# Hybrid decoder layer on eight cores: new order of the first loads, a fourth mixer-weight slot, and unequal halves of the last tile

**Trace summary.** How to read it: one execution, slowest core, us unless ns; L and a number is a source line. 1 busy time by engine, 2 the same in 40 slices (tenths; PEclk the granted TensorE clock), 3 DMA queues, 4 the chain that set the end, 5 groups by cost and what they waited for, 6 DMA issues and landing times.

```text
span 1229.1 us, 17857 instructions; the slowest of 8 cores (1219.3 to 1229.1 us)
## 1 busy us (share of the span) xinstructions
PE 1190.6 (97%) x6474; PEld 591.8 (48%) x6474; DVE 529.4 (43%) x915; ACT 428.7 (35%) x567; POOL 187.8 (15%) x216
## 2 busy tenths in 40 slices
PE   7899999999999999999999999999999999999996
PEld 4456666655534444444444444444444444444445
DVE  3422332244437753275543377542755422242145
ACT  3311011124456532457223565324573122212313
POOL 0011000000101431114300024311143000000000
PEclk9899999999999999999999999999999999999998
DMA  7478444432345346634354434467344344564444
GB/s 167 92 128 193 92 69 69 74 71 50 65 78 82 63 72 114 117 65 79 66 89 82 86 69 71 76 105 120 67 71 76 61 83 69 94 124 82 76 117 137
DMA packets 36644, 109.46 MB, mean 89 GB/s; under 512 B 4048, under 2 KB 10704, under 8 KB 36560
## 3 DMA queue, kind: packets, MB, share of 16 engines
q0 software_dynamic: 23504, 90.55, 43.7%
q1 hardware_dynamic: 11824, 17.21, 4.5%
q10 hardware_dynamic: 1232, 0.56, 0.2%
HBM read 190.45 MB, written 8.39 MB: 162 GB/s over the span
## 4 chain that ended last, share of the span: by engine, by line
PE 88%; DMA 4%; DVE 3%; ACT 2%; issue 2%; POOL 0%; ACTq 0%; DVEq 0%; SPq 0%; POOLq 0%
PE psf L584 24%; PE psf L588 24%; PE psf L608 23%; PE psm L791 4%; PE psm L702 2%; PE psm L725 2%; PE psm L636 2%; PE psm L714 2%; DVE pc_sb L1065 1%; DMA wm_sb<-win 1%; DVE x_sb L958 1%; DMA wf_sb<-wup 1%; PE ps_s L739 1%; PE psm L754 1%; PE psm L766 1%
## 5 line engine op out<-in xcount | busy, mean ns | idle before, releaser
L584 PE MATMUL psf<-h_sb,wf_sb 128*128 128x512 bf16 (+1 forms) x1488 | 328.7, 364 | 0.0
L588 PE MATMUL psf<-h_sb,wf_sb 128*128 128x512 bf16 (+1 forms) x1488 | 328.5, 364 | 0.0
L608 PE MATMUL psf<-a_sb,wf_sb 128*128 128x512 bf16 (+2 forms) x1606 | 313.4, 353 | 2.0 <-DVE x_sb L988 2.0
L979 DVE TENSOR_TENSOR a_sb<-silu_sb,psf 128x512 bf16<-128x512 bf16 (+1 forms) x198 | 127.3, 643 | 418.4 <-PE psf L588 325.1
L860 ACT ACTIVATE silu_sb<-psf 128x512 bf16<-128x512 f32 (+1 forms) x198 | 111.1, 561 | 341.5 <-PE psf L584 335.4
L608 PEld LDWEIGHTS psf<-a_sb,wf_sb 128*128 128x128 bf16 x1606 | 156.1, 98 | 147.6 <-issue 3.6
L588 PEld LDWEIGHTS psf<-h_sb,wf_sb 128*128 128x128 bf16 x1488 | 145.6, 98 | 152.5
L584 PEld LDWEIGHTS psf<-h_sb,wf_sb 128*128 128x128 bf16 x1488 | 142.7, 98 | 145.3 <-issue 3.0
L988 DVE SCALAR_TENSOR_TENSOR x_sb<-psf,x_sb 128x512 f32<-128x512 f32 (+1 forms) x152 | 91.1, 604 | 148.5 <-PE psf L608 148.2
L479 POOL DMA_DIRECT2D wf_sb<-wup x85 | 45.8, 538 | 502.7 <-PE psf L588 318.8
L860 ACT ACT_TABLE_LOAD x45 | 57.7, 1283 | 97.4 <-PE psf L584 91.1
(11 more groups left out here) (100 smaller groups left out, 813.7 us busy)
## 6 DMA issues: line engine op xcount, KB each, us to landing
wf_sb<-wup POOLq DMA_DIRECT2D x85, 512.0 KB, 5.2
wf_sb<-wdn POOLq DMA_DIRECT2D x31, 704.0 KB, 6.7
wm_sb<-win POOLq DMA_DIRECT2D x24, 512.0 KB, 6.3
wm_sb<-wout POOLq DMA_DIRECT2D x16, 512.0 KB, 5.9
outT<-x_sb SPq DMA_DIRECT2D x24, 256.0 KB, 4.9
x_sb<-xT SPq DMA_DIRECT2D x2, 2048.0 KB, 18.1
x_sb<-xT SPq DMA_DIRECT2D x8, 384.0 KB, 5.8
outT<-x_sb SPq DMA_DIRECT2D x16, 128.0 KB, 1.9
```

The costliest lines, as they stand in the source:

```text
L584: m = pe.h.matmul(pg[:, 0:n], w[:, 0, d, :], h_sb[:, d, c0:c0 + n], start=d == 0, stop=d == 7)
L588: m = pe.h.matmul(pu[:, 0:n], w[:, 1, d, :], h_sb[:, d, c0:c0 + n], start=d == 0, stop=d == 7)
L608: m = pe.h.matmul(po[:, 0:n], w[:, l, k * 128:(k + 1) * 128], a_sb[:, l, c0:c0 + n], start=l == 0, stop=l == 10)
L979: dve.h.tensor_tensor(a_sb[:, lf % 11, c0:c0 + n], silu_sb[:, g % 2, 0:n], BANK["up", g][:, 0:n], ALU.mult).then_inc(d_a, 1)
```

**Timings so far.**

- median of 3 runs: 1231.81 us
- profiled execution: 1230.66 us, span of its slowest core 1229.1 us
- TensorE busy: 1190.6 us (97%), 6474 products
- VectorE, ScalarE, GpSimd busy: 43%, 35%, 15%
- chain that ended last: TensorE 88%, DMA 4%, VectorE 3%, ScalarE 2%, issue 2%

**Computes.**

```python
x = x + 0.5 * swiglu(rmsnorm(x, ffn1_norm_g), ffn1_w_gate, ffn1_w_up, ffn1_w_down)   # D_FF 2816
h = rmsnorm(x, mix_norm_g)
q, k, v, zg = split(h @ w_in + b_in)
y = concat([rmsnorm(sliding_window_sink_attention(q, k, v, sinks)),    # window 128
            rmsnorm(chunked_spatial_gating(gelu(zg)))])                # chunks of 128
x = x + (y @ w_out + b_out)
x = x + 0.5 * swiglu(rmsnorm(x, ffn2_norm_g), ffn2_w_gate, ffn2_w_up, ffn2_w_down)
return rmsnorm(x, final_norm_g)                                        # x: 2 x 8192 x 1024, float32
```

**Patch.** The halo moves from the front of a0 to the back of a2, so that a0 and a1 are 384 contiguous tokens and only a2 is read and scaled in two pieces. The gates of the first loads are new: half of a1 is requested as soon as a0 has landed, the other half when the first unit has; a2 follows a1; third and fourth unit wait for parts of a1, the others for parts of a2. The order of the first 15 up groups changes: a0 takes one unit before a1's statistics are begun, and the norms of a1 and a2 are interleaved with products. wm_sb has four slots where it had three, and seven up units are loaded ahead where it was six. The norm of the first tile ahead of the second feed-forward block has its steps spread over seven groups in place of five. The last tile is cut at 384 and 128 tokens in place of 256 and 256, and the scaling of the final norm is issued two rows at a time between the updates of the down products. There are fewer filler products.

```diff
--- before.py
+++ after.py
@@ -14,17 +14,18 @@
 EPS = 1e-6
 NT = 2176
 G1, GM, G2, GF, BA, BO, GA, GG, LG, LB, NCV = 0, 8, 16, 24, 32, 41, 49, 53, 57, 61, 65
-NWF, NWM = 3, 3
-NFIRST = 6
-WARM = (28, 6, 6, 6, 20)
+NWF, NWM = 3, 4
+NFIRST = NWF + NWM
+WARM = (22, 3, 3, 3, 18)
 
 
 TILE = {"h": (0, 128), 0: (128, 512), 1: (640, 512), 2: (1152, 512), 3: (1664, 512),
-        "a0": (0, 384), "a1": (384, 384), "a2": (768, 384), "3a": (1664, 256), "3b": (1920, 256)}
+        "a0": (128, 384), "a1": (512, 384), "a2": (896, 384), "3a": (1664, 384), "3b": (2048, 128)}
+
 
 PASS_FFN = [0, 0, 1, 1]
 PASS_TILES = [["a0", "a1", "a2"], [2, 3], [0, 1], [2, 3]]
-PASS_COL = [0, 1152, 128, 1152]
+PASS_COL = [128, 1152, 128, 1152]
 
 
 class Queue:
@@ -64,13 +65,11 @@
             slots[at[name]].append(step)
 
 
-def norm_steps(slots, key, at):
-
-    slots[at] += [("sq", key, 0)]
-    slots[at + 1] += [("st", key, 0), ("sq", key, 1)]
-    slots[at + 2] += [("st", key, 1), ("rs", key)]
-    slots[at + 3] += [("ap", key, 0)]
-    slots[at + 4] += [("ap", key, 1)]
+def norm_steps(slots, key, at, lags=(0, 1, 2, 3, 4)):
+
+    for lag, steps in zip(lags, ([("sq", key, 0)], [("st", key, 0), ("sq", key, 1)], [("st", key, 1), ("rs", key)],
+                                 [("ap", key, 0)], [("ap", key, 1)]), strict=True):
+        slots[at + lag] += steps
 
 
 def mixer_slots(p, t0, t1):
@@ -97,7 +96,7 @@
     for at, step in ((39, ("q", t1, 0)), (40, ("q", t1, 1)), (41, ("u", t1, 0)), (42, ("u", t1, 1))):
         slots[at].append(step)
     attention(slots, t1, 1)
-    norm_steps(slots, ("n2", t0), 60)
+    norm_steps(slots, ("n2", t0), 60, (0, 2, 4, 5, 6))
     slots[69] += [("wo", t1, dm) for dm in range(4)]
     slots[70] += [("wo", t1, dm) for dm in range(4, 8)]
     norm_steps(slots, ("n2", t1), 71)
@@ -106,8 +105,9 @@
 
 def whole_norm(key):
     n = len(NORM_PARTS(key))
+    products = [[("ap", key, i, 4)] for i in range(4)] if n == 2 else [[("ap", key)]]
     return ([[("sq", key, 0)]] + [[("st", key, i), ("sq", key, i + 1)] for i in range(n - 1)]
-            + [[("st", key, n - 1), ("rs", key)], [("ap", key)]])
+            + [[("st", key, n - 1), ("rs", key)]] + products)
 
 
 def NORM_PARTS(key):
@@ -138,6 +138,8 @@
 
 def AP_ROWS(step):
 
+    if len(step) == 4:
+        return range(8 * step[2] // step[3], 8 * (step[2] + 1) // step[3])
     return range(8) if len(step) == 2 else range(4 * step[2], 4 * step[2] + 4)
 
 
@@ -165,9 +167,16 @@
     first = ffn_groups(0, 0)
     by_tile = {t: [g for g in first if g[3] == t] for t in PASS_TILES[0]}
     a0, a1, a2 = (by_tile[t] for t in PASS_TILES[0])
-    order += flat(whole_norm(("n1", "a0"))) + a0[:3]
-    order += flat(whole_norm(("n1", "a1"))) + a0[3:4] + a1[:3]
-    order += a0[4:5] + a1[3:4] + flat(whole_norm(("n1", "a2"))) + a1[4:5] + a2[:5]
+    def halves(key):
+        return ([("sq", key, r) for r in range(4)],
+                [("st", key, r) for r in range(4)] + [("sq", key, r) for r in range(4, 8)],
+                [("st", key, r) for r in range(4, 8)] + [("rs", key), ("ap", key)])
+
+    order += flat(whole_norm(("n1", "a0"))) + a0[:1]
+    sq1, sq2, st2 = halves(("n1", "a1"))
+    order += sq1 + a0[1:2] + sq2 + st2 + a1[:2] + a0[2:3] + a1[2:3]
+    sq1, sq2, st2 = halves(("n1", "a2"))
+    order += sq1 + a0[3:4] + sq2 + a1[3:4] + st2 + a0[4:5] + a1[4:5] + a2[:5]
     order += first[15:]
     order += down_groups(0, 0) + [("bp",)] + ffn_groups(0, 1)
     order += woven(down_groups(0, 1), whole_norm(("n1", 2)) + whole_norm(("n1", 3)))
@@ -180,10 +189,23 @@
     order += woven(ffn_groups(3, 0) + down_groups(3, 0) + ffn_groups(3, 1),
                    whole_norm(("nf", 0)) + whole_norm(("nf", 1)))
     order += [("dn", 3, 1, dm, 2) for dm in range(8)]
-    order += woven([("dn", 3, 1, dm, "3a") for dm in range(8)], whole_norm(("nf", 2)))
-    tail = whole_norm(("nf", "3a"))
-    order += woven([("dn", 3, 1, dm, "3b") for dm in range(8)], tail)
-    order += flat(whole_norm(("nf", "3b")))
+
+    two, a, b = ("nf", 2), ("nf", "3a"), ("nf", "3b")
+    beside = {"3a": [[("sq", two, 0)], [("st", two, 0), ("sq", two, 1)], [("st", two, 1), ("rs", two)],
+                     [("sq", a, 0), ("sq", a, 1)],
+                     [("ap", two, 0, 4), ("st", a, 0), ("st", a, 1), ("sq", a, 2), ("sq", a, 3)],
+                     [("ap", two, 1, 4), ("st", a, 2), ("st", a, 3), ("sq", a, 4)],
+                     [("ap", two, 2, 4), ("st", a, 4), ("sq", a, 5)],
+                     [("ap", two, 3, 4), ("st", a, 5), ("sq", a, 6)]],
+              "3b": [[("st", a, 6), ("sq", a, 7)], [], [("st", a, 7), ("rs", a), ("sq", b, 0)],
+                     [("sq", b, 1)], [("st", b, 0), ("sq", b, 2), ("ap", a, 0, 4)],
+                     [("st", b, 1), ("sq", b, 3), ("ap", a, 1, 4)], [("st", b, 2), ("sq", b, 4)],
+                     [("st", b, 3), ("sq", b, 5)]]}
+    for t in ("3a", "3b"):
+        for dm in range(8):
+            order += beside[t][dm] + [("dn", 3, 1, dm, t)]
+    order += [("st", b, 4), ("sq", b, 6), ("st", b, 5), ("sq", b, 7), ("ap", a, 2, 4), ("st", b, 6), ("st", b, 7),
+              ("rs", b), ("ap", a, 3, 4), ("ap", b)]
     return order
 
 
@@ -336,9 +358,9 @@
         most = []
         for step in ORDER:
             if step[0] == "dn" and step[1] == p and step[2] == second:
-                f0, m = TILE[step[4]]
-                if f0 < e0 + n and e0 < f0 + m:
-                    most.append((step[3], NO[step]))
+                for f0, m in ((896, 256), (0, 128)) if step[4] == "a2" else (TILE[step[4]],):
+                    if f0 < e0 + n and e0 < f0 + m:
+                        most.append((step[3], NO[step]))
         return [max(c for d, c in most if d == r) for r in range(8)]
 
     X_READY = {}
@@ -389,7 +411,7 @@
         else:
             free_at = [PLACE[held["m", i]] if ("m", i) in held else -1 for i in range(NWM)]
             if u[0] == "wz":
-                first = min((0, 1), key=lambda i: max(free_at[i:i + 2]))
+                first = min(range(NWM - 1), key=lambda i: max(free_at[i:i + 2]))
                 places = [("m", first), ("m", first + 1)]
             else:
                 places = [("m", min(range(NWM), key=lambda i: free_at[i]))]
@@ -409,12 +431,11 @@
     def x_pieces(t):
 
         e0, n = TILE[t]
+        if t == "a2":
+            return [(0, 256, x_sb[:, :, 768:1024]), (256, 384, xh)]
         if e0 >= 128:
             return [(0, n, x_sb[:, :, e0 - 128:e0 - 128 + n])]
-        out = [(0, 128, xh)]
-        if n > 128:
-            out.append((128, n, x_sb[:, :, 0:n - 128]))
-        return out
+        return [(0, 128, xh)]
 
     def LANDED_AT(u):
         (ring, s), count = LANDED[u][0]
@@ -422,15 +443,22 @@
 
 
     def program_sp(sp):
+        def rows(t, i, e0, n):
+            sp.h.dma_start(out=x_sb[:, 2 * i:2 * i + 2, e0 - 128:e0 - 128 + n],
+                           in_=xTv[:, 2 * i:2 * i + 2, e0:e0 + n]).then_inc(x_in[f"{t}_{i}"], 16)
+
         for i in range(4):
-            sp.h.dma_start(out=x_sb[:, 2 * i:2 * i + 2, 0:256],
-                           in_=xTv[:, 2 * i:2 * i + 2, 128:384]).then_inc(x_in[f"a0_{i}"], 16)
-        for t in ("a1", "a2"):
-            e0, n = TILE[t]
-            sp.wait_ge(*LANDED_AT(("wu", 0, 1 if t == "a1" else 4)))
-            for i in range(4):
-                sp.h.dma_start(out=x_sb[:, 2 * i:2 * i + 2, e0 - 128:e0 - 128 + n],
-                               in_=xTv[:, 2 * i:2 * i + 2, e0:e0 + n]).then_inc(x_in[f"{t}_{i}"], 16)
+            rows("a0", i, *TILE["a0"])
+        for i in range(4):
+            if i == 0:
+                sp.wait_ge(x_in["a0_3"], 16)
+            if i == 2:
+                sp.wait_ge(*LANDED_AT(("wu", 0, 0)))
+            rows("a1", i, *TILE["a1"])
+        sp.wait_ge(x_in["a1_3"], 16)
+        for i in range(4):
+            rows("a2", i, 896, 256)
+            sp.h.dma_start(out=xh[:, 2 * i:2 * i + 2, :], in_=xTv[:, 2 * i:2 * i + 2, 0:128]).then_inc(x_in[f"a2_{i}"], 16)
         sp.wait_ge(p_up, 15)
         sp.h.dma_start(out=bp_sb[:, :, :], in_=bsrep_d).then_inc(c_bp, 16)
         sp.h.dma_start(out=far_sb[:, :], in_=far_d).then_inc(c_far, 16)
@@ -510,8 +538,8 @@
         firsts = [l for l in LOADS if l[0] < 0 and l[2][0] == "wu"]
         early = [l for l in LOADS if l[0] < 0 and l[2][0] != "wu"]
         later = [l for l in LOADS if l[0] >= 0]
-        gate = {0: (x_in["a0_0"], 32), 1: (x_in["a0_2"], 32), 2: (x_in["a0_3"], 32), 3: (x_in["a1_1"], 16),
-                4: (x_in["a1_3"], 16), 5: (x_in["a2_1"], 16)}
+        gate = {0: (x_in["a0_0"], 16), 1: (x_in["a0_2"], 16), 2: (x_in["a1_1"], 16), 3: (x_in["a1_3"], 16),
+                4: (x_in["a2_1"], 32), 5: (x_in["a2_3"], 32), 6: (x_in["a2_3"], 32)}
         for i, (_, _, u, _) in enumerate(firsts):
             pool.wait_ge(*gate[i])
             load(u)
@@ -821,7 +849,7 @@
             r0, r1 = rows[0], rows[-1] + 1
             pieces = x_pieces(key[1])
```

(6 more changed lines are left out.)

**Forecast.** TensorE was taken to bound the kernel, 1190.6 of 1229.1 us busy, so only its idle, fill or lower-clock time could return. Start 10, middle 5.5 and end 3 sum to 18.5 us of 1231.8: about 1213 us, range 1206 to 1222.

**Effect.** The kernel now needs 1.2% less time.

The changed kernel took 1215.61 us, median, against 1231.41 us for the kernel before in the same runs: a ratio of 0.9875, 95% interval 0.9853 to 0.9897, 1.25% faster, 15.4 us by the ratio. A second measurement of the same pair gave 0.9865 (0.9848 to 0.9883). The forecast was 1213 us.

The account below looks back on a forecast made before the run.

Parts of the forecast that it names:

- the end: Last stores and scaling: the 128-token piece shortens squares, statistics and scaling, with eight stores still behind it; 3 us gained.
- the start: First loads: most of a1's and the fourth unit's waits go, and about 1 us from a0's scaling; 10 us gained.
- The statistics: Middle of the kernel: spread steps meet the 3.9 us wait for squares; counted as 2.5 us.
- the middle: TensorE's waits for squares and input weights between start and end; 3.0 + 2.5 us, entered as 5.5 us.
- New waits for a1's statistics: Start: these waits give back some of the time won from the transfers; the start's estimate after them is 10 us.
- The clock: Start, in the case for the other side: TensorE's clock drops in more gaps; no size of its own.
- The slots: Middle of the kernel: the fourth mixer-weight slot meets the wait for input weights; 3.0 us.
- The discount taken in the forecast: Middle of the kernel: the wait for squares is 3.9 us, but only 2.5 us was counted.
- The doubt that products of 128 tokens might be held by their weight loads: End, last tile's 128-token piece: short products may be limited by weight loads; no separate size.
- The other side: Interleaved start stalls TensorE, split scaling delays last updates: about 1233 us; slower by over 2% had chance 0.01.

**Why the total came out, and which terms were off.**

The largest part of the gain is that waits for mixer weights ended on the cores that had them, and it is about a third. With three slots for these weights (and six up units ahead) in the otherwise changed kernel, the ratio to the kernel before was 0.9913; with four it was 0.9875 and 0.9865: 5 to 6 us of the 15.4. The fourth slot alone in the kernel before gave 0.9955, 5.5 us. The rest is the spread statistics ahead of the second feed-forward block, 4 us; the end, about 3 us; and the start, 1 to 3 us.

The slowest cores of the two profiles say the same by stages: of 15.5 us, 1.8 lie in the start, 5.7 in pass 1, 2.7 in pass 2 and 5.3 from there on. The statistics have 2.1 us each of pass 2 and of what follows; so 6.3 us are left for the slots and 3.2 us for the end.

The forecast of 1213 us lay 2.6 us below the measured 1215.6 us, inside its range of 1206 to 1222 us. It was a sum of 10 us for the start, 5.5 us for the middle and 3 us for the end. That the total came out is luck: the start was put some 8 us too high and the middle some 4 to 5 us too low.

**The start, 10 us forecast, 1 to 3 us measured.** The step that failed was to take two transfers on the chain, of tile a1 (5.68 us) and of the fourth weight unit (7.60 us), as time that TensorE would get back. They did leave the chain. But TensorE had not stood idle through them. The kernel before in the two stretches (busy time of each engine, granted clock, DMA share, GB/s):

```profile
20.00:26.00 6.00, 5.51 (x34) 3.05 (x32) 1.71 (x4) 3.06 (x6) 0.00 (x0) 1.00 0.79 204
26.00:34.30 8.30, 1.94 (x8) 0.71 (x9) 3.61 (x8) 3.95 (x6) 1.05 (x2) 0.78 0.82 168
```

The first number behind the length is TensorE's: it worked 5.51 us of 6.00 and 1.94 us of 8.30, so about 7 us could come back and not 13.3.

And new waits took the place of the old. a1's rows still needed their statistics, ScalarE's table load, Ln, Exp and the scaling, and TensorE stood 3.4 us for that from 24.6 us on. The scaling of a2 filled VectorE from 50.2 to 55.5 us ahead of the two products that free PSUM banks, and TensorE stood another 3.6 us. Up to the twelfth group it stood idle 14.5 us before and 15.1 us after; only the fillers took less, 7.9 us in place of 10.3. So the group started 1.8 us earlier, not 10. With the old start put back, the kernel took 1218.6 us, and its pass 0 ended in the mean at 248.7 us against 246.2 and 247.0 us. New waits for a1's statistics were named in the forecast and priced at about 4 us (13.3 us for the transfers and 1 us for a0's scaling, less the 10); the wait for a2's banks was not named.

The clock, also named, cost something too. With filler products in the idle stretch ahead of a1's first group its clock was 1.00 where it was 0.51, and the group took 4.0 us in place of 5.0 us on the slowest core. For a2's first group the half clock costs 1.7 us. But the old start had lost time to it as well, in the first group behind the wait for the fourth unit (granted clock 0.57 from 34.3 to 38.0 us). These are its two halves on the chain of the kernel before, which take 1.30 us each at full clock:

```profile
34.29 2.72 PE psf L584 x8
37.00 1.59 PE psf L588 x8
```

That is 1.7 us before, and after some 2.6 us in the two groups, so the lower clock explains about 1 us of the missing 8.

On the table load this agrees with a page of the Trainium skill: "ScalarE: Activation LUTs", section "What ACT_TABLE_LOAD costs", gives about 1283 ns for the load itself, and the chain here shows 1.28 us. The further time for a drain that the section adds shows in no row here: the load starts at 24.63 us and Ln at 25.93 us.

**The slots, 3.0 us forecast, 5 to 6 us measured.** The mechanism was right and the size was off. The term was one wait of 3.0 us, for one kind of weights, read on one core. The same core had another of 1.2 us for the output weights, left out of the sum, and behind the long wait TensorE's granted clock was lower. The kernel before on core 3, by stretches (busy time of each engine, granted clock, DMA share, GB/s):

```profile
340.00:350.00 10.00, 7.00 (x29) 2.77 (x27) 1.39 (x3) 3.49 (x5) 0.53 (x1) 0.90 0.91 152
```

and the same stretch of the same core after the change:

```profile
340.00:350.00 10.00, 10.00 (x50) 4.41 (x49) 2.48 (x6) 6.24 (x7) 0.05 (x1) 1.00 0.40 69
```

Before, TensorE works 7.00 us of the ten, with the DMA engines at 0.91 and a granted clock of 0.90; after, the stretch is full. Pass 1 took 333.6 us on that core and 327.9 us on four others, 5.7 us for waits of 4.2 us; half clock from 348.1 to 351.5 us makes up the difference. The waits also fell differently on every core: of the output weights core 6 waited 5.1 us in all, core 7 none. To read one core's table gave a sample, and the price was that of the slowest of eight. The seventh up unit ahead has a share: with the slot alone, four cores still waited 0.5 to 1.2 us for input weights; with both, and the old start, none did. By the kernel's order of loads the unit matters because it shifts the slots: the pair of weight pieces that the wait was for then needs the slot of the first q product and not of the second. Why some cores wait and others do not is not shown.

**The statistics, 2.5 us forecast, 4 us measured.** Both waits of 1.9 us for squares went, in full. No run had the spread steps alone, but the stages tell them apart: pass 2 took 338.7 us with the fourth slot alone, and 336.6 us with the whole change as well as with all of it but the new start; pass 3 went from 255.3 to 253.2 us even with the old end. The 2.1 us each is the wait and a little more. The discount taken in the forecast had no row behind it.

**The end, 3 us forecast, about 3 us measured.** The mechanism and the size held: the stores go out at about 0.5 us each, and what shortens is the time until they can start. With the old end put back, the stretch from the first down product of the cut tile to the end of the kernel took 35.3 to 35.7 us on every core, and with the new one 32.7 to 33.4 us: 2.6 us. The 2.8 to 4.1 us that the times give hold waits for down weights besides, which fell on six cores ahead of that stretch. The doubt that products of 128 tokens might be held by their weight loads found nothing: 22 of them took 1.39 us, 0.06 us each, where 11 of 256 tokens took 1.36 us.

**The other side**, a start that stalls more than it wins with an end that loses, did not come. Its first half is close to what the start did: it won little.

**What to carry to other kernels.**

When the metric is the slowest of several cores, compare the cores stage by stage before pricing a wait: one that strikes only some cores, from transfers that land with little to spare, can be worth its worst case, and here an added buffer slot bought nearly that (5 to 6 us, where the table of one core showed 3.0 us). A transfer on the chain is worth only the time that the engine stands idle for it, and of that only what lies between it and the next thing that holds the same product: read the engine's busy time beside the chain, and follow the tile through its norm, its scaling and its banks before counting the transfer as gain. And a sum can come out with its terms wrong, so read the terms back one by one.

**What the hardware showed.**

After a wait of 3.0 us for weights (core 3 before, from 344.2 to 347.2 us) the granted clock fell: TensorE ran at 1.2 in place of 2.4 GHz for 3.4 us, so the wait cost more than its length.

```profile
348.10:351.40 3.30, 3.30 (x10) 1.07 (x9) 0.00 (x0) 1.01 (x1) 0.00 (x0) 0.50 0.29 57
```

What half clock costs depends on what paces the work. On core 4 after the change, a1's first group ran almost wholly at half clock and lost 1.0 us of its 5.0, since VectorE's rows, 0.53 us each, would have held it to 4.0 us anyway; a2's first group, which had all its rows, lost 1.7 us in 3.4 us of half clock.

Filler products in the idle stretch kept the clock at 1.00 on the next group, on all eight cores; placed behind a stretch of 3.5 us in which TensorE stood still, they did not keep it on seven of eight. The Trainium skill, page "TensorE: Matmul & The Clock Gate", section "What's actually happening", has it that activity releases a throttled default; the first set of fillers agrees with that (1.00 against 0.51).
